# First attention: probabilities scaled by ScalarE before the values, values made feature by feature

**Trace summary.** The page is one execution under the profiler, slowest core; times in us unless marked ns, Lnnn a source line. Parts: engine busy times, 40 slices in busy tenths (PEclk is TensorE's granted clock), DMA queues, the critical chain, the costliest instruction groups (busy, mean ns, idle before and its releaser), DMA issues. The chain is left out here.

```text
span 549.6 us, 9119 instructions; the slowest of 8 cores (538.6 to 549.6 us)
## 1 busy us (share of the span) xinstructions
PE 443.1 (81%) x3492; PEld 380.3 (69%) x3492; DVE 403.3 (73%) x728; ACT 215.2 (39%) x405; POOL 252.6 (46%) x199
## 2 busy tenths in 40 slices
PE   2879988999999999999999998989849026654564
PEld 2879978999999999889889888979625001111112
DVE  2554998999999899889999787975353774644433
ACT  3753433544453565554555476664311100000001
POOL 0300257899996666664353074110000677662520
PEclk9889999999999999999999998999958557886777
DMA  8997888888988797557666278879994799999990
GB/s 204 287 329 242 283 245 230 267 255 263 258 260 261 233 286 232 175 187 241 192 253 212 74 238 273 244 264 304 332 340 163 219 320 312 324 323 317 332 321 24
DMA packets 38923, 139.02 MB, mean 253 GB/s; under 512 B 4704, under 2 KB 5344, under 8 KB 38368
## 3 DMA queue, kind: packets, MB, share of 16 engines
q1 hardware_dynamic: 23184, 82.67, 48.4%
q0 software_dynamic: 9216, 33.56, 19.0%
q10 hardware_dynamic: 6480, 22.22, 12.7%
HBM read 138.29 MB, written 0.13 MB: 252 GB/s over the span
## 5 line engine op out<-in xcount | busy, mean ns | idle before, releaser
L879 DVE TENSOR_TENSOR WL<-raw,WH 128x1024 fp32r<-128x1024 f32 x86 | 126.4, 1477 | 17.1 <-ACT WH L541 17.0
L541 ACT ACTIVATE WH<-raw 128x1024 fp32r<-128x1024 f32 x104 | 107.0, 1053 | 31.9 <-DMA raw<-stream 21.4
L2221 PE MATMUL ps<-v_rows,wd 128*32 128x512 f32 x128 | 54.0, 796 | 60.2 <-DMA v_rows<-peer_v,ids 30.5
L1699 PE MATMUL ps<-X,WH 128*128 128x256 f32 x528 | 97.3, 286 | 2.7 <-DVE WL L879 2.7
L1699 PEld LDWEIGHTS ps<-X,WH 128*128 128x128 f32 x528 | 82.2, 192 | 3.5 <-issue 2.4
L2221 PEld LDWEIGHTS ps<-v_rows,wd 128*32 128x32 f32 x128 | 13.6, 134 | 99.9 <-issue 87.6
L1699 PE MATMUL ps<-X,WL 128*128 128x256 f32 x264 | 74.7, 283 | 0.0
L1515 DVE CUSTOM_DVE_ANT_0 u_rows<-u_rows,ps 128x1024 f32<-128x1024 f32 x32 | 37.2, 1218 | 46.9 <-DMA u_rows<-peer_u,ids 46.9
L1660 POOL DMA_INDIRECT u_rows<-peer_u,ids x32 | 33.3, 1039 | 76.2 <-DVE ids L1483 66.8
L1556 POOL TENSOR_TENSOR WL<-raw,WH 128x1024 fp32r<-128x1024 f32 x18 | 49.2, 2737 | 31.3 <-ACT WH L541 30.1
L890 DVE CUSTOM_DVE_ANT_0 ada<-ada,cb 128x1024 f32<-128x1024 f32 x40 | 56.5, 1413 | 1.4 <-DMA ada<-adaT 1.4
(11 more groups left out here) (296 smaller groups left out, 1123.3 us busy)
## 6 DMA issues: line engine op xcount, KB each, us to landing
raw<-stream SPq DMA_DIRECT2D x108, 512.0 KB, 5.9
ada<-adaT ACTq DMA_DIRECT2D x39, 512.0 KB, 5.8
side<-stream SPq DMA_DIRECT2D x16, 512.0 KB, 10.4
low_home<-stream SPq DMA_DIRECT2D x8, 512.0 KB, 12.8
ada_more<-adaT SPq DMA_DIRECT2D x8, 512.0 KB, 19.0
plain<-stream SPq DMA_DIRECT2D x4, 512.0 KB, 18.2
x<-xT ACTq DMA_DIRECT2D x2, 512.0 KB, 9.1
raw<-stream SPq DMA_DIRECT2D x4, 256.0 KB, 9.3
```

The source lines that it names most:

```text
L541: act.activation(part_of(WH, c), raw_of(c), ACT.Copy).then_inc(h_done, 1)
L879: dve.tensor_tensor(part_of(WL, c), raw_of(c), part_of(WH, c).bitcast(F32), ALU.subtract).then_inc(l_done, 1)
L1699: mm = pe.matmul(out_ap, a(kc), b(kc), start=(first and kc == 0 and i == 0), stop=(last and kc == KC - 1 and i == 2))
L2221: mm = pe.matmul(ps[i % GROUP * OWN:(i % GROUP + 1) * OWN, 6 + b, :], wd[:, i, :], v_rows[:, i % V_RING, b * 512:(b + 1) * 512], start=(i ...
```

**Starting point.**

- median of 3 runs: 566.57 us (550.71 to 579.5)
- profiled execution, its own time: 551.36 us
- its span (slowest core): 549.6 us
- PE busy over the span: 443.1 us (81%)
- DVE busy over the span: 403.3 us (73%)
- ACT busy over the span: 215.2 us (39%)
- PE, DVE, ACT busy in 285 to 295 us, inside the first attention: 9.79, 9.84, 5.78 us of 10
- granted TensorE clock there: 1.00
- PE waits for ACT's `pr` (L674), in 235 to 330 us: 0.4 us, once

**Computes.**

```python
m = jnp.maximum(jnp.max(scores, axis=-1, keepdims=True), sink)
p = jnp.exp(scores - m)
denom = jnp.sum(p, axis=-1, keepdims=True) + jnp.exp(sink - m)
p = (p / denom).astype(v_band.dtype)
o = jnp.einsum('bnhrqk,bnkhd->bnqhrd', p, v_band).reshape(b, s, B_WIDTH)
y = o * jax.nn.silu(g)
return y @ w_out
```

**Change tried.** ScalarE multiplies the probabilities by 1/sum in four pieces (`scaled_probs`), after it has made the gate's tanh, and TensorE turns them only then. The values are made with `vB` as the stationary operand, so they come out with features on the partitions: four products of 256 and 128 columns in the place of six of 64. `o_out` on VectorE and `turn_out` on TensorE are gone. ScalarE also takes over the addition of the query's bias. The turning of the probabilities stands one kc later (5 in the place of 4) in the feature tile, and at step 8 behind three parts of the first output tile instead of two.

```diff
+            def scaled_probs(p, g):
+                act.wait_ge(rc_ready, up(p + 1, g, 2))
+                for h in range(2):
+                    for t in range(NT):
+                        k = 2 * h + t
+                        keys = (slice(0, P), slice(P, 3 * P))[t]
+                        act.activation(pr_h[:, h, keys], pr_h[:, h, keys], ACT.Copy,
+                                       scale=small_rc[:, p % 2, k:k + 1]).then_inc(pn_ready, 1)
...
+                if 1 <= m < 8:
+                    act.wait_ge(t_ready, up(m + 2, g, 2))
+                    if g is not None or m >= 1:
+                        act.wait_ge(q_ready, up(m, g, 2))
+                    act.activation(qb[:, (m + 1) % 2, :], tmp[0][:, :], ACT.Identity,
+                                   bias=vec[:, V_BQ + up(m, g, 2):V_BQ + up(m, g, 2) + 1]).then_inc(qb_ready, 1)
                 if 1 <= m <= 8:
                     exps(m - 1, g, True)
...
                     act.activation(th[:, m % 2, :], gr2[:, m % 2, :], ACT.Tanh).then_inc(gate_ready, 1)
+                if 1 <= m <= 8:
+                    scaled_probs(m - 1, g)
...
-            def o_out(p, g):
-
-                dve.wait_ge(o_mm, up(p + 1, g, 2))
-                dve.wait_ge(rc_ready, up(p + 1, g, 2))
...
-                dve.tensor_tensor(on[:, :, :].rearrange("p t (h d) -> p t h d", h=2),
-                                  ps[:, 2 + (p + 1) % 2, T:2 * T].rearrange("p (t h d) -> p t h d", t=NT, h=2),
-                                  r, ALU.mult).then_inc(on_ready, 1)
...
-                    dve.wait_ge(ot_mm, up(m - 2, g, 2))
+                    dve.wait_ge(o_mm, up(m - 2, g, 2))
...
-                    soft_in(m - 1, g, True, query_bias)
+                    soft_in(m - 1, g, True)
...
-                if 2 <= m <= 9:
-                    o_out(m - 2, g)
...
-                    if kc == KC // 2 and between is not None:
+                    if kc == 5 and between is not None:
                         between()
...
             def turn_probs(p, g, blocks):
-                pe.wait_ge(p_ready, up(4 * p + 4, g, 8))
+                pe.wait_ge(pn_ready, up(4 * p + 4, g, 8))
...
-            def values(p, g, v_of, near=False):
+            def values(p, g):
 
                 pe.wait_ge(pt_ready, up(2 * p + 2, g, 4))
...
+                o = ps[:, 2 + (p + 1) % 2, :]
+                for kt, (blocks, at0) in enumerate((((0, 2), T), ((2, 3), T + P))):
                     for h in range(2):
...
+                        hs = slice(h * HD, (h + 1) * HD)
+                        n = (blocks[1] - blocks[0]) * P
+                        mm = pe.matmul(o[hs, at0:at0 + n], vB[:, kt, hs],
+                                       pT[:, h, blocks[0]:blocks[1], :].rearrange("p b q -> p (b q)"),
+                                       start=(kt == 0), stop=(kt == 1), skip_group_check=True)
                 mm.then_inc(o_mm, 1)
-
-            def turn_out(p, g):
-                pe.wait_ge(on_ready, up(p + 1, g, 2))
-                for t in range(NT):
-                    mm = pe.transpose(ps[:, 2 + (p + 1) % 2, T + t * P:T + (t + 1) * P], on[:, t, :], ident)
-                mm.then_inc(ot_mm, 1)
...
                 if m == 8:
                     pe.wait_ge(rope_s, 8)
-                    out_part(0, 0, 2)
+                    out_part(0, 0, 3)
                     turn_probs(6, None, 3)
-                    out_part(0, 2, 4)
+                    out_part(0, 3, 4)
...
-                if 2 <= m < 8:
-                    turn_out(m - 2, g)
```

More of the change, by code:

```diff
@@ L247, in two_block_kernel @@
         vB = at("vB", 94, [P, NT, P])
-        on = at("on", 95, [P, NT, P])
         t3 = at("t3", 96, [P, 2, T])
@@ L337, in two_block_kernel @@
         p_ready, es_ready, den_ready, rc_ready = sem("p_ready"), sem("es_ready"), sem("den_ready"), sem("rc_ready")
-        pt_mm, pt_ready, o_mm, on_ready, ot_mm = (
-            sem("pt_mm"), sem("pt_ready"), sem("o_mm"), sem("on_ready"), sem("ot_mm"))
+        pn_ready, pt_mm, pt_ready, o_mm = sem("pn_ready"), sem("pt_mm"), sem("pt_ready"), sem("o_mm")
         gate_ready = sem("gate_ready")
@@ L1131, in soft_sum @@
                 dve.reciprocal(small_rc[:, par, :], small_den[:, par, :]).then_inc(rc_ready, 1)
-            def o_out(p, g):
-                dve.wait_ge(o_mm, up(p + 1, g, 2))
-                dve.wait_ge(rc_ready, up(p + 1, g, 2))
-                if g is not None or p >= 1:
-                    dve.wait_ge(ot_mm, up(p, g, 2))
-                r = small_rc[:, p % 2, :].rearrange("p (h t) -> p t h", h=2).unsqueeze(3).broadcast_to([P, NT, 2, HD])
-                dve.tensor_tensor(on[:, :, :].rearrange("p t (h d) -> p t h d", h=2),
-                                  ps[:, 2 + (p + 1) % 2, T:2 * T].rearrange("p (t h d) -> p t h d", t=NT, h=2),
-                                  r, ALU.mult).then_inc(on_ready, 1)
             def swa_step(m, g=None):
@@ L1162, in swa_step @@
                     rope_scale(m + 1, m % 2, g)
-                def query_bias():
-                    if m < 8:
-                        rope_bias(m + 1, column(vec[:, V_BQ:V_BQ + 8], m, g, 2), g)
                 if 1 <= m <= 8:
-                    soft_in(m - 1, g, True, query_bias)
+                    soft_in(m - 1, g, True)
                     dve.wait_ge(gate_ready, up(m, g, 2))
@@ L1864, in turn_probs @@
                 mm.then_inc(pt_mm, 1)
-            def values(p, g, v_of, near=False):
+            def values(p, g):
                 pe.wait_ge(pt_ready, up(2 * p + 2, g, 4))
-                for t in range(NT):
-                    kts = range(t + 1) if near else range(NT)
+                o = ps[:, 2 + (p + 1) % 2, :]
+                for kt, (blocks, at0) in enumerate((((0, 2), T), ((2, 3), T + P))):
                     for h in range(2):
[L1872 to L1876, removed]
-                mm.then_inc(o_mm, 1)
-            def turn_out(p, g):
-                pe.wait_ge(on_ready, up(p + 1, g, 2))
-                for t in range(NT):
-                    mm = pe.transpose(ps[:, 2 + (p + 1) % 2, T + t * P:T + (t + 1) * P], on[:, t, :], ident)
-                mm.then_inc(ot_mm, 1)
+                        hs = slice(h * HD, (h + 1) * HD)
[3 more added lines that the diff above has]
+                                       start=(kt == 0), stop=(kt == 1), skip_group_check=True)
+                mm.then_inc(o_mm, 1)
             def out_part(n, k0, k1):
@@ L1928, in swa_step @@
                         pe.wait_ge(yf_ready, AG + 6)
-                    values(m - 2, g, lambda kt, h: vB[:, kt, h * HD:(h + 1) * HD], True)
+                    values(m - 2, g)
                 if m < 8:
@@ L1953, in swa_step @@
                         out_part(n, 6, 7)
-                if m >= 8:
-                    turn_out(m - 2, None)
                 if m == 8:
```

**Estimate beforehand.** The prediction took a closed loop through the reciprocal, not throughput, to set the attention step: about 11.0 us against 9.67. Six steps at 1.3 us more, start and tail nothing, net about 8 us on 551; put at 560 us, range 552 to 576.

**Effect.** Change in run time: +3.2%.

The changed kernel is slower: 1.0317 times the kernel before, with a 95% interval of 1.0276 to 1.0359. The medians of ten runs each are 572.69 us (566.15 to 578.92) and 557.98 us (550.11 to 579.5). A ratio of 1.0317 on 551 us is about 17.5 us.

What follows compares the result with a forecast made beforehand.

Steps and rivals of the forecast that it cites:

- That two full engines do not mean that relieving them gains time: First attention, TensorE and VectorE both full: throughput alone would gain about 3 us over seven steps, but the change closes a loop.
- The loop's length: One attention step, mask operation through reciprocal, scaling, turning and scores to the next mask: about 11.0 us against 9.67.
- six steps at 1.3 us more: Attention steps in which TensorE waits at the turning, about 1.3 us more each: 7.8 us in all.
- VectorE's part: Mask operation to reciprocal: 7.8 us, less bias and copy 6.5, plus 0.4 for the sum's addition and the reciprocal.
- ScalarE's passes: Four scaling passes between reciprocal and turning: 0.42 us for 256 columns, less for 128, overlapped, about 1.3 us.
- The step that failed: Start and tail of the attention: an extra tile hides the wait, lost copy and turns pay for scaling; nothing net.
- The strongest other way: VectorE's stretch before the reciprocal does not shrink, waiting for weights and tiles: step 12 us, kernel 567 us; over 2% slower, 0.30.
- the likeliest case: Whole kernel within 2% of before, chance 0.66: VectorE's stretch loses bias (0.91 us) and copy (0.42 us), net about 8 us slower.

**Why the prediction was right about the loop and wrong about the time.**

The prediction was 560 us, slower by 1.5%, in a range of 552 to 576 us; measured was 1.0317 times the kernel before (1.0276 to 1.0359), about 17.5 us and so twice what was forecast, with a median of 572.69 us.

**The main cause.** The change puts the reciprocal of the softmax's sum and four ScalarE passes between the exponentials and the turning of the probabilities. TensorE's next scores stand behind that turning, VectorE's next mask operation behind the scores, and the next reciprocal at the end of VectorE's step. This loop sets the step: 10.79 us instead of 9.66, with 16.9 us of waits for the scaling on TensorE where there had been 0.5. With the passes and the wait both left out, the changed kernel took 0.9884 of the time before; with the wait but no passes 1.0001; with both 1.0317. With everything kept and only the reciprocal and the scaling moved ahead in their engines' order, it took 1.0052 (1.0012 to 1.0093): most of the loss is gone, but the change is no gain even so.

**The balance, in the stretch from the first mask operation to the last output matmul of one core:** 96.0 us before; less 4.9 for everything that the change does besides the scaling and its wait; plus 5.2 for the wait for the reciprocal; plus 15.1 for the passes behind it; is 111.4 us. The low clock is contained in both of the last two. With idle matmuls in the waits of the changed kernel, which kept the clock up in all but the last, the stretch was 3.4 us shorter.

**That two full engines do not mean that relieving them gains time** was right. The Trainium skill (Perfetto Trace Analysis, "Identifying the Most-Contended Engine") calls the engine with the highest occupancy the most contended one and says to optimize it first. TensorE and VectorE, each busy for 9.8 us of 10 in the attention, were both relieved here, and the runs agree with the rule only where no loop was closed (0.9884 of the time before).

**The loop's length** was forecast as 11.0 us and measured as 10.79: mask to reciprocal 6.18, reciprocal to turning 1.76, turning to mask 2.85. The mechanism held, and six steps at 1.3 us more were forecast (7.8 us) where the six distances from the second mask operation to the eighth grew by 7.7. That the numbers agree so well is in part luck. VectorE's part, up to the end of the reciprocal, was put at 6.9 us and is 6.36: the forecast had read it from a step of the kernel before (core 6) in which VectorE stood idle for 0.68 us until the data for a tile of another product had landed, which usual steps do not have:

```profile
270.73 1.23 DVE L890 CUSTOM_DVE_ANT_0 ada<-ada,cb 128x1024 f32<-128x1024 f32 x1 [0.68 <-DMA ada<-adaT]
```

ScalarE's passes were put at 1.3 us and take 1.58 from the end of the reciprocal to the turning. A usual step grew by 1.1 us, and 1.0 of the 7.7 is the low clock in one step, which the forecast had not counted.

**The step that failed** is the treatment of both ends of the attention, which were counted as nothing net: "the start has an extra tile to hide in, and at the tail the lost copy and turns pay for the scaling". Neither holds. At the start TensorE does have an extra feature tile to work on, but VectorE's way from the mask operation to the reciprocal is longer by more than that: 10.25 us (230.82 to 241.07) where a usual step has 6.18. It holds the scaling and the bias of that extra tile, a 1.5 us wait for ScalarE's split of a weight, and two small operations that took 2.1 us instead of 0.3. In the kernel before it was as long (10.32 us), and the first reciprocal came 2.8 us after the first turning, which could be read from its timeline. The first turning and the first reciprocal on core 7, of the kernel before and then of the changed kernel:

```profile
241.60 0.82 PE L1863 MATMUL ps<-idio,pr 128*128 128x128 f32 x6
...
244.36 0.18 DVE L1131 RECIPROCAL small<-small 128x4 f32<-128x4 f32 x1
...
241.07 0.18 DVE L1146 RECIPROCAL small<-small 128x4 f32<-128x4 f32 x1
...
242.83 1.54 PE L1861 MATMUL ps<-idio,pr 128*128 128x128 f32 x6 [3.91 <-ACT pr L683]
```

With the scaling behind the reciprocal the first turning waited 3.9 us, and the first distance between mask operations grew from 11.87 to 17.52 us. With idle matmuls in the wait, and so at the full clock, it was 15.12 us; so of this growth of 5.65 us the low clock is 2.40 and the wait 3.25. At the tail the last distance between turnings grew from 8.53 to 10.41 us, and from the last mask operation to the last output matmul it was 28.5 instead of 26.5 us. This comes with the passes, and with the low clock that begins there at 319.9 us: with the wait for the reciprocal but no passes it was 26.1 us. Start and tail cost about 7.6 us (5.65 and 2.0) where nothing was counted, almost half of the loss.

**What the prediction left out** is TensorE's clock. In the 3.9 us wait the granted clock fell to 0.50, which is 1.2 GHz, and it stayed there for 6.8 us (241.4 to 248.2). It fell again later, and one step in which it did took 11.84 us instead of 10.79. With idle matmuls in the waits the clock stayed at 1.00 in both places, and the kernel took 1.0219 instead of 1.0317 of the time before. The Trainium skill (TensorE: Matmul & The Clock Gate, "HAM oscillation — how this bites in real kernels") describes waits between groups of matmuls that send the engine back to the lower clock, so that the next group starts at half rate; the trace agrees, with the turning behind the 3.9 us wait taking 1.54 us where a usual one takes 0.87.

**The strongest other way** had the time right (567 us, slower by over 2%) by a reason that did not come: a step of 12 us, because VectorE would wait for weights. VectorE's stretch from mask to reciprocal did shrink, from 7.22 to 6.18 us in a usual step. That is 1.04 us; the likeliest case had taken off 1.33 for the bias and the copy.

**What stays open.** The stretch accounts for 15.4 of the 17.5 us; about 2 us are not accounted for. One profiled execution of each kernel cannot place them: on core 7 its whole span grew by only 9.8 us (547.0 to 556.8), since what stands ahead of the stretch took 3.2 us less and what follows 2.3 us less than in the kernel before. On cores 0 to 3, 6 and 7 what follows takes 214 to 220 us before and 214 to 222 after. In the changed kernel cores 0, 2, 3 and 6 show a lower clock for 3.4 to 6.8 us at about 350 us, behind the attention; in the kernel before, cores 1 and 6 do for 3.4 us at 333 and 338 us. Why it falls there, and what it costs the slowest core, was not tried.

**What to carry to other kernels.**

Before moving a factor to another place of a pipeline, follow the value around the loop: who makes it, at which place in its engine's order, and what that engine needs from the one that will now wait. If the loop is longer than the step, the passes in it are paid in full, and relieving the busiest engines gains nothing. Moving the late producer ahead shortens the loop; here that took the kernel from 1.0317 to 1.0052 of the time before, and the loop, at 9.80 us, was still longer than the old step of 9.66. Work out the first and the last turn of such a loop by themselves, and count the clock where TensorE would wait for microseconds.

**What the runs showed of the hardware that was not expected.**

The values in the new form are cheaper than their columns let expect. Four products in float32, two passes each, give 4 passes of 256 and 4 of 128 columns. At the 0.22 us by which the two 256-column passes of the rotary product start apart, and half of it for 128 columns, they would take about 1.3 us one behind the other, an estimate. On the changed kernel's core 7, the first two passes, all eight, and the next tile's first matmul:

```profile
258.67 0.44 PE L1872 MATMUL ps<-pT,vB 128*64 128x256 f32 x2
...
258.67 0.87 PE L1872 MATMUL ps<-pT,vB 128*64 128x256 f32 x8
259.48 0.38 PE L1697 MATMUL ps<-X2H,WH 128*128 128x256 f32 x1
```

From the first pass to the next tile's first matmul are 0.81 us; in the kernel before, the old form took 1.33:

```profile
264.78 1.52 PE L1874 MATMUL ps<-vB,pT 128*128 128x64 f32 x12 [0.19 <-ACT pT L684]
266.08 0.19 PEld L1699 LDWEIGHTS ps<-X2H,WH 128*128 128x128 f32 x1
266.11 0.36 PE L1699 MATMUL ps<-X2H,WH 128*128 128x256 f32 x1
```

The first two passes both start between 258.67 and 258.69 us, and the other six follow in such pairs. So the products of the two heads, each 64 columns of the array wide and with outputs on different halves of the partitions, overlap. The scores, 64 rows high, start in pairs as well. The Trainium skill (TensorE: Matmul & The Clock Gate, "Part 3: Packing small matmuls — row/col tiling") states that small matmuls on different tiles of the array run concurrently, and these rows agree. No run here took the overlap away, so what it is worth stays an estimate.

The clock fell without a single long wait, too. At 278.9 us on core 7 of the changed kernel it went to 1.2 GHz, with the feature tile's matmuls then starting 0.21 us apart instead of 0.12, although TensorE's last waits were 1.93 and 1.92 us, one per step of 10.8 us. Other steps with the same waits kept 2.4 GHz.

The addition of the query's bias took VectorE 0.91 us in the mean before and takes ScalarE 0.49 us for the same 128x256 elements. But VectorE's time for it goes with what GpSimd does at the same time. On core 7 of the kernel before it took 0.92 to 1.25 us in six steps, each time beside a 128x1024 operation of GpSimd. With a wait for the reciprocal added, that operation had ended before the bias began, and the bias took 0.34 us six times out of six. That GpSimd is the cause was not tried, but a price read from one place in a step need not hold at another.
